# Order of transposes and value products, and the output bank, in the second and third attention of a three-attention block

## The chip, the cores and the metric

The kernel runs on one core of a Trainium2 chip. The metric is the device time of one execution in microseconds (us), as the median of the runs shown. All times below are in us unless a row says ns.

## What is computed

The reference is a transformer of two layers followed by a third block, with 256 tokens of width 1024 and 256 context (or memory) tokens. Each layer is a feed-forward step, an attention and another feed-forward step; the third block has an attention of three kinds of heads and then a search among 16384 experts. The change touches the second and the third attention:

```
# second attention: 16 query heads, 4 key heads, keys are 256 latent + 256 context tokens, a sink logit per head
s_w = where(|i-j| <= 128, q.k_latent * scale, -1e30);  s_c = q.k_context * scale
p   = softmax([s_w, s_c, sink]);   o = p_w @ v_latent + p_c @ v_context
# third attention: 16 heads, 6 with a dilated bias, 6 with a causal block bias, 4 over the memory tokens, 256 keys each
p = softmax(q.k * scale + bias);   o = p @ v
```

The outputs of the second go into the product with its output weights; those of the third are first normed over groups of heads (`og_c`) and then multiplied.

## The kernel before, in words

**The whole.** All weights stream from device memory through a ring of four tiles of 128x1024. For each tile ScalarE makes a high part (`w_hi`, L668) and VectorE the rest (`w_lo`, L1220), and TensorE multiplies in three passes (L2040 to L2042). This takes up most of the time. The stages are written one behind the other, in the same order, in the program of each engine; engines meet only through semaphores, and each wait is written out by hand. During the second and the third attention the ring stands still: its next three tiles are loaded and split, and no other transfer is issued.

**An attention.** `attend(pair)` stands in the program of TensorE (from L2376), of ScalarE (L935) and of VectorE (L1598), for `pair_b` (second) and `pair_c` (third). A head pair p is two heads, c = 0 and 1; there are 8 pairs. A unit u is a pair and a block of 128 queries, so there are 16 units, two of them (`per = 2`, an even and an odd one) for a pair. `LAG` is 2. Each engine runs a loop over iterations u:

- TensorE: `scores(u)` (L2395) into banks 0, 1 or 2, 3; then, in even iterations from 4 on, the value products `values(p)` (L2426) of pair p = u/2 - 2; then the transposes of unit u - 2 (L2407), into banks 4 and 5.
- VectorE: `maxima(u)` takes scale, mask or bias and maximum in one instruction for a head (`logits`, L1618) and small steps on `tiny` (L1622, L1623); `weigh(u - 1)` takes the reciprocal of the sum (L1635) and multiplies the probabilities (`probs`, L1637). In the second attention `low(p)` (L1643) follows in odd iterations from 5 on: it writes the low part of H, reading the output bank, and counts `ol_ready`.
- ScalarE: `copies(u - 2)` brings the transposed probabilities to `pT` (L965), `exps(u)` takes the exponentials (L947), and in even iterations from 4 on `o_out(p)` evacuates the output bank to the high part of H (second attention, L973) or to Qc (third, L976) and counts `o_ready`.

What waits for what: scores(u) for the maxima of unit u - 2, as both use the same banks (`max_ready`); the transposes of a unit for its weighted probabilities (`w_ready`) and for the copies of the unit before (`pT_ready`), as banks 4 and 5 are there once; the value products of a pair for the copies of both of its units (`pT_ready`) and for their output bank. `pT` has two buffers, by pair; `probs` has three, by unit.

**The output bank.** `value_bank` (L539) gives bank 6 for the second attention, for every pair, so that its value products wait until the low part of the pair before has been read out (`ol_ready`, p). In the third it gives bank 6 or 7 by turns, and the wait is for the evacuation of two pairs before (`o_ready`, p - 1). The value products of a pair are 16 matmuls of 256 columns in the second attention (four key blocks, two heads, counted twice since each product of f32 values appears as two in the trace) and 8 in the third. The transposes of a unit are 8 in the trace in the second and 4 in the third; the scores are 4 in both.

**At the ends.** Each loop runs 19 iterations: 0 and 1 have only scores, 2 and 3 also transposes, and the first value products come in iteration 4. Iterations 16 and 17 have no scores: the transposes of units 14 and 15 come there, and the value products of pair 6 in 16 and of pair 7 in 18. Behind the second attention TensorE waits for the low part of all 8 pairs (L2491) and goes on with the output product; behind the third ScalarE squares Qc for the norm (L761).

Of the kernel before, what the change touches and what calls it, by code (L numbers as in the profile page):

```python
# [147 lines left out]
def program(nc, w_stream, x_in, mem_in, small_in, const_in, rope_in, fan_in, mask_in, bias_in, sub_in, gelu_dram, out):  # L148
    with ExitStack() as ctx:
# [3 lines left out]
        def sem(name):  # L153
            return ctx.enter_context(nc.semaphore(name))
# [86 lines left out]
        bank = [ctx.enter_context(nc.psum_tensor(f"bank{n}", [P, 512], F32)) for n in range(8)]  # L241
# [52 lines left out]
        def of(stage, name):  # L294
            key = f"{stage}_{name}"
            if key not in stage_sems:
                stage_sems[key] = sem(key)
            return stage_sems[key]
# [154 lines left out]
        LAG = 2  # L453
# [19 lines left out]
        def ada_group(pair, u):  # L473

            groups = HOSTED[pair]
            return groups[u // 2] if u < 2 * len(groups) else None

        def batch_after(pair, u, k):


            return pair in HOSTED and u - k == (ada_end if pair == "pair_a" else 2 * len(HOSTED[pair]) - 1)
# [5 lines left out]
        def ada_half(u):  # L487

            return range(2 * (u % 2), 2 * (u % 2) + 2)
# [48 lines left out]

        def value_bank(pair, p):  # L539

            return bank[6 + p % 2 if pair == "pair_c" else 6]

        def unit_keys(pair, q):

            if pair == "pair_a":
                return (0, 512) if q < 2 else (NT, 512)
            return (0, 512) if pair == "pair_b" else (0, NT)
# [102 lines left out]
        def _(act):  # L650
# [214 lines left out]
            def attend_a():  # L865
# [23 lines left out]
                def o_out(p):  # L889

                    act.wait_ge(of("pair_a", "pv_ready"), p + 1)
                    if p >= 2:
                        act.wait_ge(of("pair_a", "o_summed"), p - 1)
                    nc.scalar.activation(stage_sq[:, p % 2, :], value_bank("pair_a", p)[:, :], ACT.Square, scale=P ** -0.5
                                         ).then_inc(of("pair_a", "o_sq"), 1)
                    nc.scalar.activation(Q[:, p, :], value_bank("pair_a", p)[:, :], ACT.Copy
                                         ).then_inc(of("pair_a", "o_ready"), 1)
# [37 lines left out]
            def attend(pair):  # L935
# [33 lines left out]
                def o_out(p):  # L969

                    act.wait_ge(of(pair, "pv_ready"), p + 1)
                    if pair == "pair_b":
                        nc.scalar.activation(H[:, 0, 0, p, :], value_bank(pair, p)[:, 0:NT], ACT.Copy  # L973
                                             ).then_inc(of(pair, "o_ready"), 1)
                    else:
                        nc.scalar.activation(Qc[:, p, :], value_bank(pair, p)[:, 0:NT], ACT.Copy  # L976
                                             ).then_inc(of(pair, "o_ready"), 1)
# [1058 lines left out]
        def _(pe):  # L2036
# [57 lines left out]
            def batch_turn(host):  # L2094

                pe.wait_ge(rows_ready, BATCH[host] + 1)
                turn(STRIPS[host], batch_rows(host), len(HOSTED[host]))

            def ada_product(pair, g, tiles):

                row = g - HOSTED[pair][0]
                for n in tiles:
                    t = ada_first(g) + n
                    pe.wait_ge(raw_loaded[t % R], 16 * (t // R + 1))
                for n in tiles:
                    strips(STRIPS[pair], n, raw[:, (ada_first(g) + n) % R, :], row, row == 0).then_inc(tile_used, 1)
# [269 lines left out]
            def attend(pair):  # L2376
                plan = PAIRS[pair]
                units, per, stage = plan["units"], plan["per"], plan["proj"]
                last = PROJ[stage][-1]
                if last["y"]:  # L2380
                    pe.wait_ge(of(stage, "y_ready"), last["y"])
                pe.wait_ge(of(stage, "z_ready"), last["z"])
                q_of = Qc if pair == "pair_c" else Q

                def scores(u):
                    p, q = units[u]
                    lo, hi = unit_keys(pair, q)
                    if u >= 2:

                        pe.wait_ge(of(pair, "max_ready"), u - 1)  # L2390
                    for c in range(2):
                        rows = slice(HEAD * c, HEAD * (c + 1))
                        keys = {"pair_b": K, "pair_c": Kc}[pair][rows, p // 2 if pair == "pair_b" else p,
                                                                              lo:hi]
                        ins = nc.tensor.matmul(bank[2 * (u % 2) + c][:, 0:hi - lo], q_of[rows, p, q * P:(q + 1) * P], keys,  # L2395
                                               start=True, stop=True)
                    ins.then_inc(of(pair, "s_ready"), 1)

                def transposes(u):
                    p, q = units[u]  # L2400
                    lo, hi = unit_keys(pair, q)
                    pe.wait_ge(of(pair, "w_ready"), u + 1)
                    if u >= 1:
                        pe.wait_ge(of(pair, "pT_ready"), u)
                    for c in range(2):
                        for b in range((hi - lo) // P):
                            ins = nc.tensor.transpose(bank[4 + c][:, b * P:(b + 1) * P],  # L2407
                                                      probs[:, u % 3, c, b * P:(b + 1) * P], ident)
                    ins.then_inc(of(pair, "tr_ready"), 1)

                def values(p):
                    pe.wait_ge(of(pair, "pT_ready"), per * (p + 1))

                    if pair == "pair_b":
                        if p >= 1:
                            pe.wait_ge(of(pair, "ol_ready"), p)
                    elif p >= 2:
                        pe.wait_ge(of(pair, "o_ready"), p - 1)
                    to = value_bank(pair, p)
                    nk = 4 if pair == "pair_b" else 2  # L2420
                    for k in range(nk):
                        for c in range(2):
                            t = pT[:, p % 2, c * D:c * D + nk * NT].rearrange("p (k q) -> p k q", k=nk)
                            at = (p // 2) * HEAD if pair == "pair_b" else (2 * p + c) * HEAD
                            v = (V if pair == "pair_b" else Vc)[:, k, at:at + HEAD]
                            ins = nc.tensor.matmul(to[HEAD * c:HEAD * (c + 1), 0:NT], v, t[:, k, :], start=k == 0,  # L2426
                                                   stop=k == nk - 1)
                    ins.then_inc(of(pair, "pv_ready"), 1)

                for u in range(len(units) + LAG + 1):  # L2430
                    if u < len(units):
                        scores(u)
                    if u > LAG and (u - LAG) % per == 0:
                        values((u - LAG) // per - 1)
                    if LAG <= u < len(units) + LAG:
                        transposes(u - LAG)
                    if batch_after(pair, u, 2):
                        batch_turn(pair)
                    g = ada_group(pair, u) if pair in HOSTED else None
                    if g is not None:  # L2440
                        ada_product(pair, g, ada_half(u))
# [46 lines left out]
            ffn(2, "pre1", "LC", 3)  # L2488
            project("qkv_b", "mix_b")
            attend("pair_b")  # L2490
            pe.wait_ge(of("pair_b", "ol_ready"), KC)  # L2491
            project_out("out_b", "L", 4)
            ffn(3, "post1", "L", 5)
            pe.wait_ge(mem_split, 3)
            project("proj_c")
            attend("pair_c")
            sums("og_c")
            project_out("out_c", "L", 6, "og_c")
# [208 lines left out]
```

## Time and profile before

| what | value |
|---|---|
| median of 3 runs | 2818.67 us (2818.17 to 2819.75) |
| the profiled execution's own time | 2818.46 us |
| its span in the trace | 2816.7 us |
| TensorE busy | 2711.8 us, 96% of the span |
| VectorE, ScalarE busy | 1858.6 us (66%), 1221.1 us (43%) |

The time of a run holds some 1.8 us that lie outside of the span. Positions such as 1550.80 are us from the start of the span. In the rows PE is TensorE, PEld its loading of weights, DVE VectorE and ACT ScalarE; L2426 is line 2426 of the kernel. The second attention lies at about 1515 to 1585, the third at about 1890 to 1929.

### The profile page before, as it was taken

How to read it: one execution, taken by the hardware profiler on the slowest of the kernel's cores; microseconds unless marked ns; L12 is line 12 of the kernel's file. 1: busy time of each engine (PE TensorE's matmuls, PEld its weight loads, DVE VectorE, ACT ScalarE, POOL GpSimd, SP SyncE). 2: the span in 40 equal slices, each digit the busy share in tenths (PEclk: the TensorE clock that was granted, in tenths of full speed). 3: DMA queues.
4: the chain of work that ended last, by engine and by line, in shares of the span. 5: the costliest groups of instructions: out<-in, count | busy, mean ns of one | idle time of the engine just before them, and what ended most of it. 6: DMA issues, size and time to landing. Idle time of an engine off the chain costs nothing.

```text
span 2816.7 us, 46627 instructions
## 1 busy us (share of the span) xinstructions
PE 2711.8 (96%) x16042; PEld 2329.1 (83%) x16042; DVE 1858.6 (66%) x3356; ACT 1221.1 (43%) x1999; POOL 161.4 (6%) x126
## 2 busy tenths in 40 slices
PE   6999999989999999999997899998999999999999
PEld 4778887747888888888885699986998999888888
DVE  6877346486877437776348665556698777777765
ACT  5222235374422224222245554466444555555543
POOL 0000013100100001000011100000250000000000
PEclk9999999999999999999999999999999999999999
DMA  7554322212454433544232155642465555676754
GB/s 276 194 192 174 105 98 83 75 61 75 176 182 179 142 105 130 191 180 167 102 105 68 61 180 187 223 143 83 161 224 187 175 177 173 230 241 241 242 196 140
DMA packets 144846, 445.34 MB, mean 158 GB/s; under 512 B 16080, under 2 KB 44880, under 8 KB 144208
## 3 DMA queue, kind: packets, MB, share of 16 engines
q1 hardware_dynamic: 112896, 409.51, 42.3%
q10 hardware_dynamic: 31824, 34.09, 3.4%
q8 instruction: 86, 1.41, 0.2%
q14 instruction: 40, 0.33, 0.0%
HBM read 428.33 MB, written 15.20 MB: 157 GB/s over the span
## 4 chain that ended last, share of the span: by engine, by line
PE 88%; DVE 5%; ACT 3%; issue 2%; DMA 1%; POOL 0%; SPq 0%; ACTq 0%; DVEq 0%
PE bank L2040 23%; PE bank L2042 22%; PE bank L2041 22%; PE bank L2563 12%; PE bank L2532 2%; PE bank L2426 1%; DVE w_lo L1220 1%; PE bank L2268 1%; PE bank L2331 1%; PE bank L2407 1%; PE bank L2090 1%; DMA ada_start<-w_stream_dram 1%; ACT w_hi L668 1%; DVE part L1375 1%; ACT probs L874 0%
## 5 line engine op out<-in xcount | busy, mean ns | idle before, releaser
L2040 PE MATMUL bank<-H,w_hi 128*128 128x256 f32 (+1 forms) x3344 | 1104.9, 330 | 13.0 <-DVE H L1256 6.7
L2042 PE MATMUL bank<-H,w_lo 128*128 128x256 f32 (+1 forms) x3344 | 1080.3, 323 | 0.0
L2041 PE MATMUL bank<-H,w_hi 128*128 128x256 f32 (+1 forms) x3344 | 1080.0, 323 | 0.0
L1220 DVE TENSOR_TENSOR w_lo<-raw,w_hi 128x1024 fp32r<-128x1024 f32 x605 | 739.0, 1228 | 456.4 <-ACT w_hi L668 455.7
L668 ACT ACTIVATE w_hi<-raw 128x1024 fp32r<-128x1024 f32 x628 | 659.8, 1051 | 231.6 <-PE bank L2042 192.4
L2040 PEld LDWEIGHTS bank<-H,w_hi 128*128 128x128 f32 x3344 | 638.8, 191 | 84.5 <-issue 26.3
L2041 PEld LDWEIGHTS bank<-H,w_hi 128*128 128x128 f32 x3344 | 639.4, 191 | 51.9 <-issue 4.3
L2042 PEld LDWEIGHTS bank<-H,w_lo 128*128 128x128 f32 x3344 | 638.7, 191 | 49.1
L1375 DVE SCALAR_TENSOR_TENSOR part<-ada_side,cs,part 128x512 f32<-128x512 f32 x420 | 288.5, 747 | 1.7 <-DMA ada_side<-w_stream_dram 1.7
L2040 PE MATMUL bank<-act_hi,w_hi 128*128 128x512 f32 (+1 forms) x770 | 267.4, 347 | 0.0
L2042 PE MATMUL bank<-act_hi,w_lo 128*128 128x512 f32 (+1 forms) x770 | 266.9, 347 | 0.0
L2041 PE MATMUL bank<-act_lo,w_hi 128*128 128x512 f32 (+1 forms) x770 | 266.9, 347 | 0.0
L815 ACT ACTIVATE act_hi<-stage_y 128x512 f32 (+3 forms) x88 | 51.0, 579 | 353.9 <-DVE stage_y L1393 353.9
L2040 PEld LDWEIGHTS bank<-act_hi,w_hi 128*128 128x128 f32 x770 | 145.8, 189 | 18.2
L2041 PEld LDWEIGHTS bank<-act_lo,w_hi 128*128 128x128 f32 x770 | 145.8, 189 | 18.2
L2042 PEld LDWEIGHTS bank<-act_hi,w_lo 128*128 128x128 f32 x770 | 145.8, 189 | 18.0
L2563 PE MATMUL bank<-w_hi,pw_hi 128*128 128x512 f32 x512 | 158.0, 390 | 1.2 <-DVE pw_lo L1911 1.2
L2563 PE MATMUL bank<-w_hi,pw_lo 128*128 128x512 f32 x512 | 157.8, 389 | 0.0
L2563 PE MATMUL bank<-w_lo,pw_hi 128*128 128x512 f32 x512 | 157.7, 389 | 0.0
L1393 DVE TENSOR_TENSOR stage_y<-stage_raw,bank 128x512 f32<-128x512 f32 (+1 forms) x88 | 54.6, 620 | 133.9 <-PE bank L2042 133.9
L811 ACT ACTIVATE stage_raw<-bank 128x512 f32<-128x512 f32 (+1 forms) x88 | 47.8, 543 | 204.7 <-PE bank L2042 204.6
L1147 ACT ACTIVATE pw_hi<-pw 128x256 fp32r<-128x256 f32 x128 | 53.4, 417 | 176.6 <-PE bank L2563 144.1
(236 smaller groups left out, 2399.2 us busy)
## 6 DMA issues: line engine op xcount, KB each, us to landing
raw<-w_stream_dram SPq DMA_DIRECT2D x636, 512.0 KB, 3.4
ada_side<-w_stream_dram SPq DMA_DIRECT2D x120, 512.0 KB, 4.0
gelu_scratch<-gelu ACTq DMA_DIRECT2D x108, 128.0 KB, 3.5
gelu_in<-gelu_scratch ACTq DMA_DIRECT2D x108, 128.0 KB, 3.4
ada_start<-w_stream_dram SPq DMA_DIRECT2D x16, 512.0 KB, 14.7
bias<-bias_in_dram ACTq DMA_DIRECT2D x1, 3072.0 KB, 10.0
X<-x_in_dram SPq DMA_DIRECT2D x1, 2048.0 KB, 8.4
mem<-mem_in_dram SPq DMA_DIRECT2D x1, 1024.0 KB, 5.4
```

The costliest lines, as they stand in the source:

```text
L668: nc.scalar.activation(w_hi[:, s, :], raw[:, s, :], ACT.Copy).then_inc(hi_ready, 1)
L811: nc.scalar.activation(stage_raw[:, jj, 0:w], bank[2 * jj][:, 0:w], ACT.Silu).then_inc(silu_done, 1)
L815: nc.scalar.activation(act_hi[:, 2 * i + jj, 0:w], stage_y[:, jj, 0:w], ACT.Copy).then_inc(act_hi_ready, 1)
L1147: nc.scalar.activation(pw_hi[:, b, :], pw[:, b, :], ACT.Copy).then_inc(of("peer", "w_hi"), 1)
L1220: nc.vector.tensor_tensor(w_lo[:, s, :], raw[:, s, :], w_hi[:, s, :].bitcast(F32), ALU.subtract).then_inc(lo_ready, 1)
L1375: ins = nc.vector.scalar_tensor_tensor(out=part[:, v, :], in0=src, scalar=scale, in1=part[:, v, :], op0=ALU.mult, op1=ALU.add)
L1393: nc.vector.tensor_tensor(stage_y[:, jj, 0:w], stage_raw[:, jj, 0:w], bank[2 * jj + 1][:, 0:w], ALU.mult).then_inc(a_ready, 1)
L2040: nc.tensor.matmul(to, w_hi[:, s, cut], hi, start=first, stop=False, skip_group_check=True)
L2041: nc.tensor.matmul(to, w_hi[:, s, cut], lo, start=False, stop=False, skip_group_check=True)
L2042: return nc.tensor.matmul(to, w_lo[:, s, cut], hi, start=False, stop=last, skip_group_check=True)
L2532: ins = nc.tensor.matmul(bank[q][:, n * P:(n + 1) * P], spread2[:, q % 2, n, :], spread1[:, q % 2, n, :], start=True, stop=True)
L2563: ins = nc.tensor.matmul(bank[2 * half + dh][:, :], weights[:, b, toks], tile[:, t % R, dh * 512:(dh + 1) * 512], start=first and n == 0, ...
```

## The change

The value products of the second attention alternate between banks 6 and 7, and wait for the low part (`ol_ready`) of two pairs before and no longer of the pair before. In both attentions an iteration that has value products and transposes issues the transposes first. The order within either is as before. The programs of ScalarE and VectorE have the same instructions in the same order; those that read the output bank read the one that `value_bank` names.

```diff
@@ -538,7 +538,7 @@
         def value_bank(pair, p):
 
-            return bank[6 + p % 2 if pair == "pair_c" else 6]
+            return bank[6 + p % 2 if pair != "pair_a" else 6]
 
@@ -2411,11 +2411,8 @@
                 def values(p):
                     pe.wait_ge(of(pair, "pT_ready"), per * (p + 1))
 
-                    if pair == "pair_b":
-                        if p >= 1:
-                            pe.wait_ge(of(pair, "ol_ready"), p)
-                    elif p >= 2:
-                        pe.wait_ge(of(pair, "o_ready"), p - 1)
+                    if p >= 2:
+                        pe.wait_ge(of(pair, "ol_ready" if pair == "pair_b" else "o_ready"), p - 1)
                     to = value_bank(pair, p)
@@ -2430,10 +2427,10 @@
                 for u in range(len(units) + LAG + 1):
                     if u < len(units):
                         scores(u)
+                    if LAG <= u < len(units) + LAG:
+                        transposes(u - LAG)
                     if u > LAG and (u - LAG) % per == 0:
                         values((u - LAG) // per - 1)
-                    if LAG <= u < len(units) + LAG:
-                        transposes(u - LAG)
                     if batch_after(pair, u, 2):
                         batch_turn(pair)
```

## Rows read from the trace of the kernel before

**Rows 1.** The page: busy time of TensorE and others, and the clock it was granted.

```profile
PE 2711.8 (96%) x16042; PEld 2329.1 (83%) x16042; DVE 1858.6 (66%) x3356; ACT 1221.1 (43%) x1999; POOL 161.4 (6%) x126
...
PEclk9999999999999999999999999999999999999999
```

**Rows 2.** Windows around both attentions: stretch, length, busy by engine, clock, DMA share, GB/s.

```profile
1515.00:1590.00 75.00, 60.14 (x357) 35.83 (x358) 49.06 (x172) 46.71 (x124) 0.00 (x0) 0.90 0.01 2
...
1890.00:1932.00 42.00, 32.67 (x202) 17.83 (x203) 26.79 (x129) 30.21 (x111) 0.00 (x0) 0.96 0.02 9
```

**Rows 3.** Timeline, second attention, steady: start, duration, engine, line, operation [idle <-releaser].

```profile
1550.80 1.95 PE L2426 MATMUL bank<-pT,V 128*64 128x256 f32 x16 [1.08 <-DVE H L1643]
...
1552.68 1.09 PE L2407 MATMUL bank<-consts,probs 128*128 128x128 f32 x8
...
1553.81 1.09 ACT L965 ACTIVATE pT<-bank 128x512 f32<-128x512 f32 x2 [2.12 <-PE bank L2407]
...
1554.88 0.75 DVE L1618 CUSTOM_DVE_ANT_0 logits<-bank,mask,small 128x512 f32<-128x512 f32 x1 [1.43 <-PE bank L2395]
...
1556.88 0.88 DVE L1637 TENSOR_SCALAR probs<-probs,tiny 128x512 f32<-128x512 f32 x2
...
1557.67 0.42 DVE L1643 TENSOR_TENSOR H<-bank,H 128x256 fp32r<-128x256 f32 x1
...
1558.24 1.95 PE L2426 MATMUL bank<-pT,V 128*64 128x256 f32 x16 [1.08 <-DVE H L1643]
```

**Rows 4.** Timeline, start of the second attention.

```profile
1521.55 0.88 DVE L1637 TENSOR_SCALAR probs<-probs,tiny 128x512 f32<-128x512 f32 x2
...
1522.49 1.86 PE L2407 MATMUL bank<-consts,probs 128*128 128x128 f32 x8 [1.83 <-DVE probs L1637]
...
1528.32 0.88 DVE L1637 TENSOR_SCALAR probs<-probs,tiny 128x512 f32<-128x512 f32 x2
1528.47 1.49 PEld L2426 LDWEIGHTS bank<-pT,V 128*64 128x64 f32 x16 [0.94 <-ACT pT L965]
```

**Rows 5.** Timeline, end of the second attention.

```profile
1573.11 3.00 PE L2426 MATMUL bank<-pT,V 128*64 128x256 f32 x16 [2.14 <-DVE H L1643]
...
1576.05 1.66 PE L2407 MATMUL bank<-consts,probs 128*128 128x128 f32 x8
...
1578.98 1.06 PE L2407 MATMUL bank<-consts,probs 128*128 128x128 f32 x8 [1.27 <-ACT pT L965]
...
1581.22 3.35 PE L2426 MATMUL bank<-pT,V 128*64 128x256 f32 x16 [1.17 <-ACT pT L965]
...
1584.61 0.38 ACT L973 ACTIVATE H<-bank 128x256 fp32r<-128x256 f32 x1 [3.45 <-PE bank L2426]
```

**Rows 6.** Window ahead of the last but one value products, second attention.

```profile
1570.00:1573.00 3.00, 0.98 (x8) 0.74 (x8) 2.86 (x11) 3.00 (x10) 0.00 (x0) 1.00 0.00 0
```

**Rows 7.** Timeline, third attention, steady.

```profile
1902.19 1.08 PE L2426 MATMUL bank<-pT,Vc 128*64 128x256 f32 x8 [0.44 <-ACT pT L965]
...
1903.20 0.66 PE L2407 MATMUL bank<-consts,probs 128*128 128x128 f32 x4
...
1904.54 0.42 DVE L1618 CUSTOM_DVE_ANT_0 logits<-bank,bias 128x256 f32<-128x256 f32 x1 [0.58 <-PE bank L2395]
...
1905.76 0.62 DVE L1637 TENSOR_SCALAR probs<-probs,tiny 128x256 f32<-128x256 f32 x2
...
1906.40 1.08 PE L2426 MATMUL bank<-pT,Vc 128*64 128x256 f32 x8 [0.44 <-ACT pT L965]
```

**Rows 8.** Timeline, third attention, first value products.

```profile
1896.88 0.62 DVE L1637 TENSOR_SCALAR probs<-probs,tiny 128x256 f32<-128x256 f32 x2
...
1897.89 1.17 PE L2426 MATMUL bank<-pT,Vc 128*64 128x256 f32 x8
```

**Rows 9.** Timeline, end of the third attention.

```profile
1925.75 0.63 PE L2407 MATMUL bank<-consts,probs 128*128 128x128 f32 x4 [0.84 <-ACT pT L965]
...
1927.13 1.08 PE L2426 MATMUL bank<-pT,Vc 128*64 128x256 f32 x8 [0.75 <-ACT pT L965]
```

## The prediction

> **What bounds the kernel now.** I read the page first. TensorE is granted its upper clock level nearly everywhere and is the engine that works longest, so the program is a chain of TensorE work, and a microsecond taken from a stretch in which TensorE waits goes through to the end [rows 1]. The change touches two such stretches. The table of windows gives their size: in 75 us around the second attention TensorE works 60.1 us, in 42 us around the third 32.7 us; VectorE and ScalarE work less than that in both, and the DMA share is 0.01 and 0.02, so no transfer has a part in it [rows 2]. In both, three engines hand one another work in a ring, and what counts is the longest way round it for a pair (two units), not a busy share.
>
> The chain of waits and the timeline give that ring. In the second attention a period runs from one burst of value products (V) to the next, 1550.80 to 1558.24, 7.44 us: V, from its start to the start of the even unit's transposes (T), 1.88; from T's start, over the scores of the odd unit, to VectorE's logits 2.20; logits to the end of the weighted probabilities 2.88 and of the low part of H 3.21 (1554.88 to 1557.67 + 0.42); 0.15 until V starts, whose idle time is put down to H [rows 3]. There are six such periods (V of head pairs 0 to 6). ScalarE sat idle 2.12 us before its copies, so it is not in the ring. In the third attention the period is 4.21 us, and V waits for ScalarE's copies pT, not for VectorE [rows 7].
>
> **The change part by part.** It adds and removes no matmul, no evacuation and no DMA; SP's and POOL's queues are passed by nothing. Two things happen: in an iteration with value products, T goes ahead of V (L2430 to L2436), and the wait of V in the second attention asks for the low part of two pairs back, with bank 7 beside bank 6 (L541, L2414).
>
> (a) What T waits for. T of the even unit waits for that unit's weighted probabilities (`w_ready`) and the copies before (`pT_ready`); V waits for the same copies. V now stands behind T in TensorE's queue, and behind V the scores of the odd unit, for which VectorE waits. So the new ring is: probabilities ready, T, V, scores of the odd unit, logits and probabilities. Before, V could run while VectorE was still weighing; now all of V lies behind it. That is the cost of the change, and it decides the rest.
>
> (b) Second attention, steady. The terms: V 1.88; T to logits 2.20; logits to the end of the probabilities 2.88 [rows 3]; the step from the probabilities to T 0.06, from the start of the stage, where T was released by them (1521.55 + 0.88 to 1522.49) [rows 4]. Sum 7.02 instead of 7.44, so 0.42 less: the low part's 0.33 leaves the ring and so does 0.09 of wake-up. The low part itself runs behind the probabilities on VectorE, beside T. Is another way round longer? VectorE's own work for a pair is two times the 2.79 from logits to H and H's 0.42, 6.0; ScalarE had 2.12 idle; both stay under 7.02. What neither trace nor row shows is how T followed at once by V, and V by the scores, stand on TensorE. V to T and T to scores are back to back now; I take the new neighbours at the same price. The bounds: 0.1 us less or 0.1 us more in a period, the size of the wake-up steps (0.06 and 0.15) [rows 3, 4].
>
> (c) The second bank. With T ahead, V starts at least T's 1.0 us after the probabilities, and the low part is done 0.33 us after them [rows 3]. The old wait would be met by then. So I cost the bank at nothing: its cover is T. Without (a) it would matter.
>
> (d) Start of the second attention. The first V began at 1528.47 on copies already made; the probabilities for the T now ahead of it end at 1528.32 + 0.88, so T starts at 1529.26 [rows 4]. That is 0.79 late, once. Six periods of 7.02 later T of unit 14 starts at 1571.38, where V of pair 6 started at 1573.11: a gain of 1.73.
>
> (e) End of the second attention. There are no scores left to separate T and V. Before: V, T of unit 14, a wait for its copies (1.27 us idle), T of unit 15, V of pair 7 [rows 5]. After: T 14, V, T 15; the copies of unit 14 run beside V, and the idle 1.27 goes. The clock matters here. TensorE sat idle 2.14 us before V, having worked 0.98 of the last 3 us at full clock [rows 6], and V took 3.00 where it takes 1.95: the 1.2 GHz level was granted from within it. The last V took 3.35 as well, after only 1.1 us of T between idle times of 1.27 and 1.17 [rows 5]. After the change the idle time ahead of T 14 stays 2.1 us, so I keep the first fall: T 1.66 and V 2.94 (1573.11 to 1576.05) give 4.60. For the last V I take the upper level: T, V and T come in one run ahead of it, and an idle time of about 1.1 left the clock alone in every steady period. T 15 to V stays 2.24, V to its evacuation 1.97 instead of 3.39. So the evacuation starts at 1571.38 + 4.60 + 2.24 + 1.97 = 1580.19, instead of 1584.61: the stage gains **4.4 us**. Bounds: no fall at all, T 1.09 and V 1.88, 1.6 more; the last V low too, 1.4 less.
>
> The Trainium skill, "TensorE: Matmul & The Clock Gate", section "A second HAM failure mode: psum-queue depth-cycling", says that cycling through PSUM banks with short pauses between groups of matmuls can make the clock swing between its two levels. By that the second attention, now on two banks, would lose time as in rival 3 and not gain 4.4. The trace of before speaks against it so far: the third attention does cycle two output banks and its V takes 1.08 with no fall [rows 7].
>
> (f) Third attention. It already has two banks; only the order changes. The same ring: V 1.01, T to logits 1.34, logits to the end of the probabilities 1.84 (1904.54 to 1905.76 + 0.62), 0.06: 4.25 instead of 4.21 [rows 7]. ScalarE, which set the old period, gets its copies made beside V and has slack; VectorE takes its place. So no gain in steady state, rather 0.04 a period lost. The first T is free: its probabilities end at 1897.50, and V could start only at 1897.89 [rows 8]. T of unit 14 then starts at 1897.89 + 6 x 4.25 = 1923.39. From there T 0.66, V 1.01 and the 1.38 from T of unit 15 to the last V give 1926.44, instead of 1927.13 [rows 9]: **0.7 us** gained, all of it at the end.
>
> **Sum**: 4.4 + 0.7 = 5.1 us. The profiled execution took 2818.46 us (span 2816.7 and 1.8 around it), the median is 2818.67, 0.2 above: 2813.4 by the one and **2813.5** by the other, which I give. What this measurement can tell from no change is 0.2%, 5.6 us, so I forecast a real but small gain just inside that bound. The stages behind start from the last evacuation and shift as a whole; the weight tiles they start with are loaded, so nothing waits for a fixed time.
>
> **Rivals.**
> 1. The clock does not fall at the end of the second attention. For: it hangs on one idle stretch, and whatever comes ahead of it now ends 1.7 us sooner. Against: the idle stretch ahead is as long as before. The time: 1.6 less, 2811.9. Chance 0.22.
> 2. The gain is partly lost: the last V stays at the lower level (1.4), or each new neighbour on TensorE costs 0.1 in twelve periods (1.2), or both. 2814.7 to 2816.1. For: the last V has an idle time ahead of it still. Chance 0.24. With it the case in which the second attention's ring stays at 7.44 through a wait I did not see (the low part's bank or the T bank), leaving only the ends: T of unit 14 at 1529.26 + 6 x 7.44 = 1573.9, the evacuation at 1582.7, 1.9 + 0.7 gained, 2816.1.
> 3. Slower, by one mechanism: with V and T in one block TensorE's waiting also comes in one block, 1.2 us ahead of T, instead of 1.08 and 0.21, and the lower level is granted in steady periods. A period then costs 1.6 more (T and V 4.60 instead of 2.97). From the fourth of twelve periods the gain is gone; in all six of the second attention it is 9.8 - 5.1, 2823.4. Against: the pause is hardly longer than those of before, at full clock. Chance 0.05.
> 4. The reordering does nothing because V was the thing waited for: then T and V swap with equal sums and the time stays 2818.7. Against: the idle time is put down to H, which only V read. It is within the 0.24.
>
> **The numbers.** The forecast itself has 0.49, with about 0.7 either side. The range takes in rival 1 with half a microsecond below it and the low end of rival 2 with 0.6 above, as the runs of before lie 1.6 apart: 2811.4 to 2816.8. Faster by over 0.2% is below 2813.0: rival 1 and some three tenths of the forecast's own chance, 0.36. Slower is rival 3, 0.05. The rest, 0.59, is within 0.2%.
>
> **What would show it.** In the steady second attention V to V 7.0 us, T released by the probabilities and no idle time put down to H; T followed at once by V. In the third, T released by the probabilities rather than V by pT, and a period of 4.2 to 4.3. At both ends T of unit 15 directly behind V. The forecast is wrong if the period in the second stays at 7.4 or falls below 6.9, if the third's moves by over 0.1, or if granted clocks differ in steady periods.

## The result, and the profile after

| | before | after |
|---|---|---|
| median of 10 runs | 2819.18 us (2815.88 to 2820.89) | 2811.44 us (2809.71 to 2813.93) |
| profiled execution, span | 2818.46, 2816.7 | 2811.15, 2809.4 |

The ratio is 0.9973, with a 95% interval of 0.9964 to 0.9982: 7.7 us less, 5.1 to 10.1 by the interval. The forecast was 5.1 us less, 2813.5, in a range of 2811.4 to 2816.8.

The page of after: span, and busy time by engine.

```profile
span 2809.4 us, 46626 instructions
...
PE 2710.1 (96%) x16042; PEld 2326.3 (83%) x16042; DVE 1856.7 (66%) x3356; ACT 1222.9 (44%) x1999; POOL 161.2 (6%) x126
```

The 7.3 us between the two spans lie in few places. From the first scores to the last evacuation the second attention takes 63.0 us (1514.88 to 1577.88) instead of 69.1 (1515.54 to 1584.61): 6.07 less. The third takes 38.22 (1883.40 to 1921.62) instead of 38.12: 0.10 more. The stretch between the two is 305.5 long in both. The remaining 1.3 are 0.66 ahead of the second attention and 0.66 behind the third, in code that is the same; what made them was not looked for.

The timeline of after, second attention, steady (columns as in [rows 3]; V, the value products, are at L2423 now; T are the transposes, H the low part). T is released by the probabilities, V follows at once, and nothing is put down to H:

```profile
1542.49 0.42 DVE L1643 TENSOR_TENSOR H<-bank,H 128x256 fp32r<-128x256 f32 x1
...
1542.63 1.09 PE L2407 MATMUL bank<-consts,probs 128*128 128x128 f32 x8 [0.91 <-DVE probs L1637]
...
1543.66 1.95 PE L2423 MATMUL bank<-pT,V 128*64 128x256 f32 x16
...
1545.53 1.13 PE L2395 MATMUL bank<-K,Q 64*128 64x512 f32 x4
...
1546.71 0.75 DVE L1618 CUSTOM_DVE_ANT_0 logits<-bank,mask,small 128x512 f32<-128x512 f32 x1 [1.01 <-PE bank L2395]
...
1548.71 0.88 DVE L1637 TENSOR_SCALAR probs<-probs,tiny 128x512 f32<-128x512 f32 x2
...
1549.65 1.09 PE L2407 MATMUL bank<-consts,probs 128*128 128x128 f32 x8 [0.91 <-DVE probs L1637]
...
1550.68 1.95 PE L2423 MATMUL bank<-pT,V 128*64 128x256 f32 x16
```

V to V is 7.02 (1543.66 to 1550.68), as worked out: T 1.03, V 1.87, scores to logits 1.18, logits to the end of the probabilities 2.88, 0.06 to T. H starts with the tail of the probabilities and ends at 1542.91, 0.75 ahead of V.

The end of the second attention in the same timeline, to be held against [rows 5]. Both V take 1.95 and the T of unit 15 stands directly behind V. Behind the wait for the probabilities ahead of the T of unit 14 (1.97), only the wait of 1.18 for the copies is left. From that T to the last evacuation it is 7.17, where before it was 11.50 from V of pair 6:

```profile
1570.71 1.09 PE L2407 MATMUL bank<-consts,probs 128*128 128x128 f32 x8 [1.97 <-DVE probs L1637]
...
1571.74 1.95 PE L2423 MATMUL bank<-pT,V 128*64 128x256 f32 x16
...
1573.62 1.09 PE L2407 MATMUL bank<-consts,probs 128*128 128x128 f32 x8
...
1575.88 1.95 PE L2423 MATMUL bank<-pT,V 128*64 128x256 f32 x16 [1.18 <-ACT pT L965]
...
1577.88 0.38 ACT L973 ACTIVATE H<-bank 128x256 fp32r<-128x256 f32 x1 [2.05 <-PE bank L2423]
```

The windows of after (stretch, length, busy by engine, clock, DMA share, GB/s): the end of the second attention, its steady part, and the first 10 us of the third, where the lower level was granted nearly throughout.

```profile
1571.00:1574.00 3.00, 3.00 (x28) 2.02 (x26) 1.21 (x4) 1.72 (x6) 0.00 (x0) 1.00 0.00 0
...
1535.00:1571.00 36.00, 29.79 (x199) 16.85 (x200) 29.89 (x108) 28.02 (x78) 0.00 (x0) 1.00 0.01 1
1883.40:1893.40 10.00, 8.91 (x34) 4.93 (x36) 7.04 (x37) 5.67 (x22) 0.00 (x0) 0.52 0.09 33
```

The third attention, steady, against [rows 7]: T to T is 4.10 or 4.11 (1901.06 to 1905.17), released by the probabilities.

```profile
1901.06 0.65 PE L2407 MATMUL bank<-consts,probs 128*128 128x128 f32 x4 [0.58 <-DVE probs L1637]
...
1901.65 1.08 PE L2423 MATMUL bank<-pT,Vc 128*64 128x256 f32 x8
...
1902.66 0.70 PE L2395 MATMUL bank<-Kc,Qc 64*128 64x256 f32 x4
...
1903.41 0.43 DVE L1618 CUSTOM_DVE_ANT_0 logits<-bank,bias 128x256 f32<-128x256 f32 x1 [0.80 <-PE bank L2395]
...
1904.22 0.17 DVE L1623 TENSOR_SCALAR tiny<-tiny 128x2 f32<-128x2 f32 x1
1904.30 0.16 DVE L1635 RECIPROCAL tiny<-tiny 128x2 f32<-128x2 f32 x1
1904.49 0.62 DVE L1637 TENSOR_SCALAR probs<-probs,tiny 128x256 f32<-128x256 f32 x2
...
1905.17 0.66 PE L2407 MATMUL bank<-consts,probs 128*128 128x128 f32 x4 [0.58 <-DVE probs L1637]
```

The forecast had 4.25. The reciprocal (L1635) follows `tiny` (L1623) after 0.08 here. In the timeline of before, one period ahead of [rows 7], it took 0.21, as ScalarE's sum of the exponentials, for which it waits, came only then:

```profile
1901.12 0.20 ACT L947 ACTIVATION_READ_ACCUMULATOR probs<-logits,tiny 128x1 f32 x1
1901.14 0.17 DVE L1623 TENSOR_SCALAR tiny<-tiny 128x2 f32<-128x2 f32 x1
...
1901.35 0.17 DVE L1635 RECIPROCAL tiny<-tiny 128x2 f32<-128x2 f32 x1
```

So the 1.84 of [rows 7] held a wait for ScalarE (its sum ended at 1901.32, the reciprocal began at 1901.35), and the new order removes it.

### The profile page after: what moved, and what is told of

Read it like the earlier page. It is cut to its first block, busy times and chain, and to the rows that moved or that the text cites. A ratio compares the mean times of both kernels' runs of the same rounds, so it can differ in the third digit from the quotient of the medians.

```text
span 2809.4 us, 46626 instructions
## 1 busy us (share of the span) xinstructions
PE 2710.1 (96%) x16042; PEld 2326.3 (83%) x16042; DVE 1856.7 (66%) x3356; ACT 1222.9 (44%) x1999; POOL 161.2 (6%) x126
## 4 chain that ended last, share of the span: by engine, by line
PE 88%; DVE 6%; ACT 2%; issue 2%; DMA 1%; SPq 0%; POOL 0%; ACTq 0%; DVEq 0%
PE bank L2040 23%; PE bank L2041 22%; PE bank L2042 22%; PE bank L2560 12%; PE bank L2529 2%; DVE w_lo L1220 1%; PE bank L2268 1%; PE bank L2331 1%; PE bank L2423 1%; PE bank L2407 1%; PE bank L2395 1%; PE bank L2090 1%; ACT w_hi L668 1%; DMA ada_start<-w_stream_dram 1%; DVE logits L1618 1%
```

## The experiments

"Length" is from the first scores to the start of the last evacuation in the profile; the last column is the granted clock, as a share of the full 2.4 GHz, in the 10 us from the third attention's first scores. Medians are of up to 11 runs; those of before, run with them on the same chip, were 2818.42 (first four), 2817.92 (next four) and 2818.95 (last three). In the first pair of profiles, lengths and clock were 69.1, 38.1 and 0.83 before and 63.0, 38.2 and 0.52 after.

| kernel | median | ratio (95%) | second: period, length | third: period, length | clock |
|---|---|---|---|---|---|
| order alone | 2811.86 | 0.9977 (0.9968 to 0.9986) | 7.02, 62.9 | 4.10, 38.2 | 0.51 |
| bank alone | 2814.01 | 0.9985 (0.9976 to 0.9994) | 6.89, 62.7 | 4.21, 38.1 | 0.83 |
| mixed | 2809.15 | 0.9970 (0.9961 to 0.9980) | 6.89, 60.6 | 4.10, 38.2 | 0.50 |
| changed, again | 2812.92 | 0.9979 (0.9970 to 0.9988) | 7.02, 63.0 | 4.10, 38.2 | 0.52 |
| before, again | 2818.27 (one run) | | 7.44, 68.2 | 4.21, 38.2 | 0.83 |
| second only | 2812.98 | 0.9980 (0.9971 to 0.9989) | 7.02, 63.0 | 4.22, 39.8 | 0.52 |
| third only | 2814.82 | 0.9989 (0.9980 to 0.9998) | 7.44, 66.8 | 4.10, 37.4 | 0.58 |
| mixed, 10 + 3 unused products | 2811.24 | 0.9978 (0.9969 to 0.9987) | 6.89, 59.7 | 4.10, 37.0 | 0.83 |
| before, products at the end | 2815.99 | 0.9991 (0.9982 to 1.0000) | 7.44, 65.9 | 4.22, 38.4 | 0.66 |
| mixed, 7 + 2 unused products | 2810.01 | 0.9969 (0.9958 to 0.9981) | 6.89, 62.2 | 4.10, 35.9 | 1.00 |
| mixed, again | 2808.88 | 0.9965 (0.9952 to 0.9979) | 6.89, 63.2 | 4.10, 36.4 | 0.83 |

**Order alone.** The order of the change, the bank of before (against the changed kernel):

```diff
-            return bank[6 + p % 2 if pair != "pair_a" else 6]
+            return bank[6 + p % 2 if pair == "pair_c" else 6]
...
-                    if p >= 2:
-                        pe.wait_ge(of(pair, "ol_ready" if pair == "pair_b" else "o_ready"), p - 1)
+                    if pair == "pair_b":
+                        if p >= 1:
+                            pe.wait_ge(of(pair, "ol_ready"), p)
+                    elif p >= 2:
+                        pe.wait_ge(of(pair, "o_ready"), p - 1)
```

> The order of the change in both attentions, the output bank of before (bank 6 alone in the second, wait for the low part of the pair before). Theory A (the second bank is covered by the transposes ahead of the value products): second attention with a period of 7.02 as after the change, no idle time of TensorE put down to H, time within 1 us of the changed kernel, about 2811.5. Rival B (the bank was what removed the wait on H): the period is 7.1 to 7.4, value products still released by H, time 2812.5 to 2815.

The timeline of this kernel, second attention:

```profile
1551.15 0.42 DVE L1643 TENSOR_TENSOR H<-bank,H 128x256 fp32r<-128x256 f32 x1
...
1551.30 1.09 PE L2407 MATMUL bank<-consts,probs 128*128 128x128 f32 x8 [0.91 <-DVE probs L1637]
...
1552.32 1.95 PE L2426 MATMUL bank<-pT,V 128*64 128x256 f32 x16
```

H is done at 1551.57, V starts at 1552.32 right behind T, with one bank as with two. The second bank adds nothing once the order is changed: the medians are 2811.86 and, for the changed kernel run with it, 2812.92.

**Bank alone.** The loop of before, two banks (against the changed kernel):

```diff
-                    if LAG <= u < len(units) + LAG:
-                        transposes(u - LAG)
                     if u > LAG and (u - LAG) % per == 0:
                         values((u - LAG) // per - 1)
+                    if LAG <= u < len(units) + LAG:
+                        transposes(u - LAG)
```

> Two output banks in the second attention, the order of before in both. Theory A: the value products no longer wait for H but for the copies pT, and ScalarE's ring sets the period: copies 0.96 to the exponentials, 1.51 to the evacuation, 0.26, copies 1.09 + 0.04, value products 1.88, transposes to copies 1.13, in all 6.87, so shorter than the 7.02 of the change; third attention 4.21; both ends as before (transposes of unit 15 after an idle stretch). Time: 6 x 0.57 = 3.4 less than before, about 2815.8. Rival B (order is what matters, the bank does nothing alone): period 7.44, time as before, 2819.

The timeline of this kernel, second attention: V now waits for the copies, and the period is 6.89 (1549.38 to 1556.27).

```profile
1549.38 1.95 PE L2423 MATMUL bank<-pT,V 128*64 128x256 f32 x16 [0.53 <-ACT pT L965]
...
1551.26 1.09 PE L2407 MATMUL bank<-consts,probs 128*128 128x128 f32 x8
...
1556.27 1.95 PE L2423 MATMUL bank<-pT,V 128*64 128x256 f32 x16 [0.53 <-ACT pT L965]
...
1570.05 1.95 PE L2423 MATMUL bank<-pT,V 128*64 128x256 f32 x16 [1.59 <-ACT pT L965]
```

The bank alone gives a shorter steady period than the whole change, by 0.13, and its second attention is as short, 62.7. The time is 1.8 below the expectation; 0.8 of that is that the kernel before was itself that much faster in this set. The profile holds a likely reason for the rest: the old end, with all its idle stretches, had no fall of the clock here (V of pair 6 takes 1.95), unlike before.

**Mixed order**, twice: old order in the second attention until no scores are left, new order from there and in the third; two banks. The edit to the changed kernel:

```diff
+                    ahead = pair == "pair_c" or u >= len(units)
-                    if LAG <= u < len(units) + LAG:
+                    if ahead and LAG <= u < len(units) + LAG:
                         transposes(u - LAG)
                     if u > LAG and (u - LAG) % per == 0:
                         values((u - LAG) // per - 1)
+                    if not ahead and LAG <= u < len(units) + LAG:
+                        transposes(u - LAG)
```

> Two output banks; in the second attention the order of before up to unit 15 and the order of the change only in the last iterations, where no scores are left; in the third the order of the change throughout. Theory A (a pair's own ring decides which order is better): period 6.87 in the second, 4.10 in the third, both ends as after the change; 1 to 2 us faster than the changed kernel, about 2810. Rival B (the burst of transposes and value products is itself better for TensorE or its clock): no faster than the changed kernel, 2811.5 or more.

> The mixed order once more, beside the two others: periods 6.89 and 4.10, time 1 to 3 us below the changed kernel's 2811.4 to 2812.9, about 2809.5.

Both expectations of the periods held; the two medians are 2 to 4 us below those of the changed kernel (3.8 where both ran on one chip), though the intervals of the ratios overlap. In the first profile no lower level was granted at the end of the second attention; in the repeat it was, and T and V there took 1.65 and 3.02:

```profile
1570.48 1.65 PE L2407 MATMUL bank<-consts,probs 128*128 128x128 f32 x8 [1.72 <-DVE probs L1637]
...
1572.06 3.02 PE L2423 MATMUL bank<-pT,V 128*64 128x256 f32 x16
```

So this order does not fix whether the clock falls there.

**The changed kernel and the kernel before, again**, without an edit.

> The changed kernel once more, for the clock at the ends. Theory A (whether the lower level is granted at the end of the second attention and how long it lasts at the start of the third differs between executions): periods again 7.02 and 4.10, but last value products of the second or first of the third at another level than in the first profile. Rival B (the order fixes it): the same pattern as in the first profile, no fall at the end of the second attention. Time 2811.4 either way, within 1.5.

> The kernel before once more, for its clock. Theory A (with the old order the idle stretches of the last iterations of the second attention bring the lower clock, not always but often): the same two low stretches at the end, first scores to last evacuation 69.1. Rival B (the fall in the first profile was one execution's chance): clock high there, 66.0.

Both profiles repeated their first: no fall at the end of the second attention with the change, two low stretches there before (V 3.35 again at the end). The 68.2 instead of 69.1 comes from the start, where the first transposes took 1.09 and not 1.86.

**The change in one attention only.** The condition of the mixed kernel, `ahead`, as `pair == "pair_b"` with two banks; and as `pair == "pair_c"` with the one bank and the wait of before.

> The change in the second attention alone (two banks, transposes first), the third as before. Theory A (the gain lies in the second attention, and the third adds little): second attention 63.0 from first scores to last evacuation, period 7.02; third 4.21 a period, its end with the idle stretch; time within 1 us of the changed kernel, 2812 to 2813. Rival B (the third's order gives 1.5 us or more, 5 x 0.11 in its periods and 0.9 at its end): 2813.5 to 2815. On the clock at the start of the third: if the low level there (10 us in the four kernels with the new order, 3.4 in two with the old) hangs on its own order, 3.4 here; if on what happens before, 10.

> The change in the third attention alone; the second as before. Theory A: second attention 7.44 a period and 66 to 69 long, third 4.10 a period with no idle stretch at its end, 38.2 long if the clock is low for 10 us at its start and 36.7 if for 3.4; time 0 to 1.5 below before, 2817 to 2818.5. Rival B (the orders of both are worth the same): 2815.5 or less.

With the second alone, the third kept the old order and had the same 10 us of low clock at its start as the changed kernel had. The window of it:

```profile
1883.80:1893.80 10.00, 8.90 (x36) 4.71 (x36) 6.99 (x36) 5.34 (x20) 0.00 (x0) 0.52 0.08 33
```

It was 39.78 long, against 38.22 with the new order under the same clock: the order in the third is worth 1.56, not 0.7, and not the -0.10 of the first pair of profiles, in which the old order had a clock of 0.83 in its first 10 us and the new one 0.52. The mixed kernel's repeat, new order and 0.83 as well, was 36.35 long, 1.77 less than before:

```profile
1884.80:1894.80 10.00, 8.26 (x46) 4.49 (x47) 7.28 (x38) 7.03 (x27) 0.00 (x0) 0.83 0.09 36
```

That is rival B's 1.5 for the third, though the median fell where theory A put it. The low stretch begins with the first scores, ahead of all that the change touches in the third, and came with either order. The third alone took 3.1 less in the median, more than theory A allowed and below rival B's bound. Against the first profile of before, 0.7 of that lie in the third (37.4 instead of 38.1, with more low clock at its start than before had) and 2.3 in the second, whose order is that of before: the first transposes and the last V had the upper level. So some 1.6 of the 3.1 can be put down to the order; that the rest of the median's 3.1 is clock is what one profile suggests.

**Unused products.** A `matmul` of `ident` and the constants, 128x512, whose result nothing reads. In the mixed kernel, ahead of each attention's first wait, into bank 0 (10 and 3; then 7 and 2):

```diff
+                for _ in range({"pair_b": 10, "pair_c": 3}[pair]):
+                    nc.tensor.matmul(bank[0][:, :], ident, consts[:, :, :].rearrange("p a n -> p (a n)"), start=True, stop=True)
```

> The mixed order (old order with two banks in the second attention until no scores are left, new order at its end and in the third), and TensorE given unused products (ten ahead of the first scores of the second attention, three ahead of those of the third, 128x512, into a bank that the scores overwrite) in the stretch in which it waits for VectorE. Theory A (the idle stretch ahead of an attention brings the low clock at its start): the low stretches at both starts are gone or shorter, the first transposes of the second take 1.1 and not 1.9, the third is 36.7 long and not 38.2; 2 to 4 us below the mixed order, 2805 to 2807. Rival B (the low level comes from the waits inside the first iterations): same low stretches, 2809; slower than the mixed order if the products delay the first scores.

> The mixed order with fewer unused products: seven ahead of the first scores of the second attention and two ahead of those of the third, so that they end when VectorE is ready. Theory A: no low level at the start of the second (59.7 long) and at most one stretch in the third (37), and the first scores no later than without: 2 us below the mixed order run with it, about 2807. Rival B (the clock at the starts is hidden behind the rings): no difference from the mixed order.

With 10 and 3 the second attention ran at the upper level from start to end, 59.7; but the products took 8.75 us where VectorE was ready after 6.4, so the first scores came 2.2 us late (and 1.0 late in the third), and the median was 2811.2 where 2805 to 2807 was expected of theory A. With 7 and 2 the third ran wholly at the upper level, 35.9, but a low stretch stood at the second's start all the same and one at its end. The seven products took 7.87 us, and the first scores of the second were again 1.3 us late (8.34 us behind the start of the product ahead of them, 7.05 in the mixed kernel), which the expectation had excluded. The median, 2810.0, was no lower than the 2808.9 of the mixed kernel run with it. So the clock at the starts can be held, and nothing was gained by it in these two tries; a number of products that does both was not found.

In the kernel before, in the last iterations of the second attention alone, into bank 7:

```diff
+                    for _ in range({16: 2, 17: 1, 18: 1}.get(u, 0) if pair == "pair_b" else 0):
+                        nc.tensor.matmul(bank[7][:, :], ident, consts[:, :, :].rearrange("p a n -> p (a n)"), start=True, stop=True)
```

> The kernel before with TensorE given unused products (128x512, about 0.87 us each, into bank 7, which nothing else uses there) in the last iterations of the second attention: two ahead of the value products of pair 6, one ahead of the transposes of unit 15, one ahead of the last value products. Theory A (3.1 of the 6.1 us that the change gained in the second attention are the clock at its end, 3.0 the order of work): no low level there, 66.0 from the first scores to the last evacuation and not 69.1; time 2.5 to 3.1 below before, about 2815. Rival B (the clock at the end is worth little in the median, as it comes and goes): within 1 us of before.

The window and the timeline of this kernel: the clock stays at 1.00, V takes 1.95 where it took 3.00 and 3.35.

```profile
1571.00:1584.00 13.00, 10.91 (x69) 6.48 (x68) 4.77 (x17) 7.85 (x20) 0.00 (x0) 1.00 0.00 0
```

```profile
1573.96 1.95 PE L2426 MATMUL bank<-pT,V 128*64 128x256 f32 x16 [0.42 <-DVE H L1643]
...
1580.44 1.95 PE L2426 MATMUL bank<-pT,V 128*64 128x256 f32 x16 [0.31 <-ACT pT L965]
```

The length is 65.9, as expected, and the median 3.0 below before, with no change to the order of work. The interval of the ratio, 0.9982 to 1.0000, reaches up to no gain at all, so the 3 us rest on the profile, and the median only agrees with them.

## Why the prediction was right and where it was not

**(a), (b): right.** The new ring is the one described, with its period of 7.02, in all four profiles with the new order throughout the second attention. The new neighbours on TensorE cost nothing extra.

**(c): right, shown by the order alone.** But "without (a) it would matter" is the larger truth: the bank without the reordering has the shorter period, 6.89. The 6.07 gained in the second attention are 2.5 in its six periods, less 0.8 at its start, and 4.3 at its end. In steady state the reordering gives back 0.13 a period of what the bank alone would bring.

**(d): right.** The first T started 0.79 later than a V would have (the first scores to T 13.72, before to V 12.93).

**(e): the order right, the clock not.** The fall ahead of T 14 that I kept did not come; rival 1, given 0.22, is what happened, and its 1.6 us is the miss: 4.4 + 1.6 = 6.0 forecast for that case, 6.07 measured. Of it 3.0 are clock: from V of pair 6 to the last evacuation the kernel before took 11.50, and 8.47 with its clock held by unused products; the bank alone, where the clock did not fall, took 8.47 as well. The other 3.0 are order: 8.47 less the 7.17 of after is 1.3, and with the periods and the start it makes 1.3 + 2.5 - 0.8. The last V was at the upper level, as I took it.

**(f): mis-sized.** The term was the 1.84 from logits to the probabilities. It held a wait for ScalarE that the new order takes away; it is 1.70 after (1903.41 to 1904.49 + 0.62). With that the period is 4.10, below the old 4.21 and not above: 6 x 0.15 = 0.9 more than forecast, 1.6 instead of 0.7. The first pair of profiles hid it under 10 us of low clock at the start. The prediction named a move of the third's period by over 0.1 as a sign against itself, and it moved by 0.11, to below the 4.2 to 4.3 that it expected.

**The sum.** Order gives 3.0 + 1.6 = 4.6 us, by the profiles. The medians say 7.7 (5.1 to 10.1 by the interval), and 5.5 in the repeat. The profiles show 3.0 more as clock at one place, the end of the second attention; that all that the medians have above 4.6 is clock is likely but not shown, as 1.3 between the two spans lie in code that is the same. The measured median lies inside the range by 0.04 us, and the repeat by 1.5: that the range holds it is owed to rival 1 having been taken in, and to luck in the last tenths. The forecast itself was 2.1 us too high (and 2818.67 less 5.1 is 2813.6, which it gave as 2813.5). With 1.6 for the clock in (e) and 0.9 for the term in (f) its 5.1 would have been 7.6. The case I held likeliest, within 0.2% of before, is not what was measured: 0.27%, of which the interval leaves 0.18% to 0.36%.

**Rivals.** 2 and 4 did not happen. 3, the clock falling in steady periods, is refuted: TensorE was granted 1.00 from 1535 to 1571. The swing of the clock that the Trainium skill, "TensorE: Matmul & The Clock Gate", section "A second HAM failure mode: psum-queue depth-cycling", ties to cycling through banks is not seen there, with two banks in turn.

**Open.** Why the lower level is granted at the end of the second attention in some executions and not in others, and so whether the 3.0 us of clock are an effect of the new order at all. Four profiles with the whole new order there had none; the two of before had it twice each, the third-only once, the bank alone not, the mixed order in two of four (unused products at the start counted in). TensorE's idle time ahead of the last iterations was 2.14 us before, 1.97 with the new order, 1.72 in the mixed kernels and 1.59 with the bank alone, so its length alone does not sort them: the mixed kernel had the fall in one profile and not in the other. It was not tried to shift the whole stage in time.

## What to carry to other kernels

Where engines hand one another small units in a ring, write down for each candidate order the longest way round it, each hand-over from a start to the next start, and compare these. Here that gave 7.02 (measured 7.02), 6.87 for the bank alone (6.89) and 4.25 in the third (4.10), where the busy shares told nothing of the kind. The 4.25 missed because the time between two starts can hold a wait that the new order removes, so look at what ended the step before each term. A second buffer and a reordering may each remove the same wait; try each alone, as a part or a mixture may do better than the whole (2809 against 2811 to 2813 here, with the old order kept where scores still separate the bursts; the intervals overlap).

## What the runs showed of the hardware

Executions of one kernel differ by 3 to 10 us (the third only from 2813.4 to 2816.3, the mixed one with 10 and 3 unused products from 2808.2 to 2818.4), and in part of this the granted clock can be seen. Of five executions of the mixed kernel the fastest, 2806.1, had a mean granted clock of 0.993 and the slowest, 2813.3, had 0.990; the first 10 us of the third attention ran at 0.52 in some profiles and at 0.83 in others, and two profiles of the same mixed kernel took 38.2 and 36.4 us for it. Unused products in an idle stretch of 2.1 us, and in two of 1.2 behind it, kept the upper level in the profile, and the end of the stage was 3.0 us shorter, though nothing reads their result. Placed ahead of a stage they must end before the stage can start: 8.75 us of them in a 6.4 us wait made it 2.2 us late, and a start at the upper level is worth 0.9 (69.1 and 68.2 in the two profiles of before).
